# Two of eight gathered rows of V summed on VectorE instead of TensorE

**Profile.** How to read it: one execution, slowest core, us unless ns; L and a number is a source line. 1 busy time by engine, 2 the same in 40 slices (tenths; PEclk the granted TensorE clock), 3 DMA queues, 4 the chain that set the end, 5 groups by cost and what they waited for, 6 DMA issues and landing times.

```text
span 1149.1 us, 11228 instructions
## 1 busy us (share of the span) xinstructions
PE 1001.0 (87%) x3303; PEld 538.0 (47%) x3303; DVE 641.8 (56%) x1484; ACT 273.1 (24%) x741; POOL 533.0 (46%) x589
## 2 busy tenths in 40 slices
PE   4899989999999788787977878878788999999998
PEld 4768665856554233232323323333235645575454
DVE  6356676796774774865776756844444044211522
ACT  3013232122131120111133111110112273215340
POOL 1301000667777777777777777777760012000100
PEclk9899999989999989899998998989989999999999
DMA  9998564999999999999999999999999543234400
GB/s 343 318 377 294 201 236 184 322 350 409 409 409 410 413 413 411 412 413 413 410 413 414 410 413 414 412 411 413 414 410 343 208 147 95 81 119 147 147 1 37
DMA packets 123697, 361.75 MB, mean 315 GB/s; under 512 B 13464, under 2 KB 20256, under 8 KB 123520
## 3 DMA queue, kind: packets, MB, share of 16 engines
q0 software_dynamic: 76000, 276.39, 61.1%
q1 hardware_dynamic: 45008, 82.97, 20.5%
q10 hardware_dynamic: 2640, 1.81, 0.5%
HBM read 360.08 MB, written 1.05 MB: 314 GB/s over the span
## 4 chain that ended last, share of the span: by engine, by line
PE 50%; DMA 21%; POOL 15%; issue 7%; DVE 4%; ACT 2%; SPq 1%; POOLq 0%; DVEq 0%; ACTq 0%
PE bank L1536 14%; PE bank L1492 13%; DMA R<-in_peer_u,ids 9%; POOL wring L769 8%; PE bank L1256 8%; DMA wring<-in_peer_u,ids 6%; POOL R L769 3%; DMA wring<-in_peer_v,ids 3%; PE bank L1305 2%; PE bank L1246 2%; PE bank L1237 2%; DMA wring<-in_w_in 2%; DMA modb<-in_peer_u,ids 2%; POOL modb L769 2%; POOL hT L769 1%
## 5 line engine op out<-in xcount | busy, mean ns | idle before, releaser
L1492 PE MATMUL bank<-wring,R 128*128 128x512 f32 x496 | 242.7, 645 | 51.3 <-ACT R L998 43.3
L2079 DVE CUSTOM_DVE_ANT_0 wring<-wring,bank 128x1024 f32<-128x1024 f32 x160 | 195.2, 1220 | 143.7 <-DMA wring<-in_peer_u,ids 143.3
L1492 PEld LDWEIGHTS bank<-wring,R 128*128 128x128 f32 x496 | 98.2, 204 | 193.3 <-issue 138.1
L769 POOL DMA_INDIRECT wring<-in_peer_v,ids x160 | 152.9, 955 | 55.7 <-issue 40.0
L769 POOL DMA_INDIRECT wring<-in_peer_u,ids x160 | 151.0, 944 | 52.1 <-issue 44.1
L1536 PE MATMUL bank<-wring,hT 128*128 128x512 f32 (+1 forms) x384 | 167.4, 588 | 3.0 <-ACT R L1187 2.5
L808 POOL TENSOR_SCALAR small<-small 128x2 f32<-128x2 f32 (+3 forms) x16 | 3.1, 193 | 316.3 <-ACTq L865 172.6
L1492 PE MATMUL bank<-R,modb 128*128 128x512 f32 x192 | 104.2, 705 | 40.2 <-ACT modb L998 40.1
L1536 PEld LDWEIGHTS bank<-wring,hT 128*128 128x128 f32 x384 | 71.1, 190 | 83.8 <-issue 79.6
L1492 PEld LDWEIGHTS bank<-R,modb 128*128 128x128 f32 x192 | 42.1, 225 | 102.3 <-issue 52.8
L2079 DVE CUSTOM_DVE_ANT_0 modb<-modb,bank 128x1024 f32<-128x1024 f32 x48 | 58.6, 1222 | 43.8 <-DMA modb<-in_peer_u,ids 43.8
(11 more groups left out here) (308 smaller groups left out, 1287.1 us busy)
## 6 DMA issues: line engine op xcount, KB each, us to landing
wring<-in_w_in SPq DMA_DIRECT2D x12, 2048.0 KB, 12.6
wring<-in_ada_w SPq DMA_DIRECT2D x8, 2048.0 KB, 13.4
wring<-in_w_out SPq DMA_DIRECT2D x6, 2048.0 KB, 10.3
wring<-in_ada_w SPq DMA_DIRECT2D x8, 1024.0 KB, 14.8
wring<-in_peer_wq SPq DMA_DIRECT2D x2, 2048.0 KB, 8.0
wring<-in_w_in SPq DMA_DIRECT2D x4, 1024.0 KB, 10.4
wring<-in_w_in SPq DMA_DIRECT2D x2, 1792.0 KB, 12.8
wring<-in_peer_u,ids POOLq DMA_INDIRECT x160, 11.1
```

The source lines that it names most:

```text
L769: pool.indirect_dma_start(dst, None, table, bass.IndirectOffsetOnAxis(index, 0)).then_inc(landed, 16)
L1492: last = pe.matmul(pb[half][:, :], diag[b][:, s, :], v_place(n, b, s)[:, half * 512:(half + 1) * 512], start=False, stop=closing and s == ...
L2079: dve.tensor_tensor_reduce(row, row, h_psum(t), 1.0, 0.0, ALU.mult, ALU.add, a8[:, b, s:s + 1]).then_inc(u_free, 1)
```

**Old kernel.**

- time, median of 3 runs: 1150.45 us (1149.31 to 1152.9)
- the profiled execution's own time: 1150.86 us
- its span: 1149.1 us
- busy in the span: PE / DVE / ACT / POOL: 1001.0 / 641.8 / 273.1 / 533.0 us
- products U x row on DVE (L2079), one: 1.22 us
- matmul of a diagonal with half a row of V (L1492): x496 records from `wring`, mean 645 ns
- indirect gather issued by POOL (L769), one: 0.94 to 0.96 us
- software-issued DMA (the gathers): 276.39 MB, 61.1% of 16 engines' span

**Reference program.**

```python
def block(args):
    xb, ib, gb = args
    ub = jnp.take(u_tab, ib, axis=0)
    a = jnp.einsum('td,ted->te', xb, ub, preferred_element_type=jnp.float32)
    w = gb * jax.nn.gelu(a, approximate=False)
    vb = jnp.take(v_tab, ib, axis=0)
    return jnp.einsum('te,ted->td', w.astype(vb.dtype), vb)
...
x = x + g2 * peer(h2, peer_wq[l], peer_subkeys[l], peer_u[l], peer_v[l])
```

**Modification.** A new constant SUMMED = 2. From group 8 on (counted from 0), for rows 0 and 1 of V of each group but the last, VectorE computes `summed = row * weight + summed` in SBUF (`summed` is the unused second half of `hrow`), placed ahead of its products for rows 3 and 4 of the group that follows. TensorE and ScalarE's diagonals handle rows 2 to 7. GpSimd then waits for VectorE's semaphore, not TensorE's, before it loads those two places again. The sum of tile 0 is gated and added to `xrow` in two extra operations; that of tile 1 enters the closing sum of the last group. One loop of VectorE over two pieces is written out. TensorE's zeroing matmuls read `modb` instead of `hrow`.

```diff
+SUMMED = 2
 def v_rows(n, s):
-    if 0 < n < DEEP or n > DEEP:
-        pool.wait_ge(v_free, (n - (1 if n < DEEP else 2)) * GROUP + s + 1)
+    before = n - (1 if n < DEEP else 2)
+    if n > DEEP and before >= DEEP and s < SUMMED:
+        pool.wait_ge(v_summed, (before - DEEP) * SUMMED + s + 1)
+    elif 0 < n < DEEP or n > DEEP:
+        pool.wait_ge(v_free, weighted_before(before) + weighted_rows(before).index(s) + 1)
...
 def peer_group(n, b, t, pair=None, closing=False):
-    for s in range(CLOSING if closing else GROUP):
+    for i, s in enumerate(weighted_rows(n)):
         rows_landed(pe, v_landed, n, b, s, pair)
-        pe.wait_ge(diag_ready, n * GROUP + s + 1)
+        pe.wait_ge(diag_ready, weighted_before(n) + i + 1)
...
+def sum_row(n, b, s, pair, start):
+    dve.wait_ge(weights_ready, n + 1)
+    rows_landed(dve, v_landed, n, b, s, pair)
+    row, weight = v_place(n, b, s), w8[:, b, s:s + 1]
+    if start:
+        chain.link(dve.tensor_scalar(summed, row, weight, None, ALU.mult))
+    else:
+        chain.link(dve.scalar_tensor_tensor(summed, row, weight, summed, ALU.mult, ALU.add))
+    dve.sem_inc(v_summed, 1)
...
         for s in range(GROUP):
+            row = s - 3
+            if 0 <= row < SUMMED and not (isinstance(n, int) and n <= DEEP):
...
+                sum_row(n - 1, (b + 1) % 2, row, ...
+            if isinstance(n, int) and n == NG // NT and s == 6:
+                chain.link(dve.tensor_tensor(summed, summed, modb[:, 5, :], ALU.mult))
+                chain.link(dve.tensor_tensor(xrow[:, 0, :], xrow[:, 0, :], summed, ALU.add))
             product(n, b % 2, s, t, k * (GPP // 2) + b // 2)
...
-        if s == CLOSING:
-            chain.link(dve.tensor_scalar(total, total, w8[:, 1, s:s + 1], None, ALU.mult))
-        else:
-            chain.link(dve.scalar_tensor_tensor(total, v_place(n, 1, s), w8[:, 1, s:s + 1], total, ALU.mult, ALU.add))
+        before = summed if s == CLOSING else total
+        chain.link(dve.scalar_tensor_tensor(total, v_place(n, 1, s), w8[:, 1, s:s + 1], before, ALU.mult, ALU.add))
```

More of the change, by code:

```diff
@@ L447, in v_place, with weighted_before, weighted_rows @@
             return second_v[s] if second(n, b) else vgat[:, s, :]
+        def weighted_before(n):
+            if isinstance(n, int) and n < DEEP:
+                return n * GROUP
+            return n * (GROUP - SUMMED) + DEEP * SUMMED
+        def weighted_rows(n):
+            if isinstance(n, int) and n < DEEP:
+                return range(GROUP)
+            if isinstance(n, int) and n == NG - 1:
+                return range(CLOSING)
+            return range(SUMMED, GROUP)
         def rows_landed(eng, sems, n, b, s, pair=None):
@@ L573, in program @@
         v_free = sem("v_free")
+        v_summed = sem("v_summed")
         exp_gate = sem("exp_gate")
@@ L991, in gelu, with diagonals @@
                 act.activation(g8[:, b, :], a8[:, b, :], ACT.Gelu).then_inc(gelu_ready, 1)
-            def diagonals(n, b, first=False, rows=GROUP):
+            def diagonals(n, b, first=False):
                 act.wait_ge(weights_ready, n + 1)
-                for s in range(rows):
-                    if not first:
-                        act.wait_ge(v_free, (n - 2) * GROUP + s + 1)
+                for s in weighted_rows(n):
+                    if isinstance(n, int) and n < DEEP:
+                        if not first:
+                            act.wait_ge(v_free, weighted_before(n - 2) + s + 1)
+                    elif s >= SUMMED:
+                        act.wait_ge(v_free, (n - 2) * (GROUP - SUMMED) + DEEP * SUMMED + s - SUMMED + 1)
                     act.activation(diag[b][:, s, :], ident, ACT.Copy, scale=w8[:, b, s:s + 1]).then_inc(diag_ready, 1)
@@ L1048, in piece @@
                         gelu(k * GPP + b, b % 2)
-                        diagonals(k * GPP + b, b % 2, first and b < 2, CLOSING if last and b == GPP - 1 else GROUP)
+                        diagonals(k * GPP + b, b % 2, first and b < 2)
                     if early is not None and 0 < GPP * early + b <= len(late_router()):
@@ L1503, in _ @@
                     pe.wait_ge(zeros_set, 1)
+                    drained(pe, ("ada", 11))
                 for half in range(2):
                     pb = claim(pe, ("peer", t, half))
-                    pe.matmul(pb[:, :], zeros, hrow[:, t, half * 512:(half + 1) * 512], start=True, stop=False,
+                    pe.matmul(pb[:, :], zeros, modb[:, 5, half * 512:(half + 1) * 512], start=True, stop=False,
                               skip_group_check=True)
@@ L2097, in second_head @@
                     chain.wait()
+            summed = hrow[:, 1, :]
+            def sum_row(n, b, s, pair, start):
[7 more added lines that the diff above has]
+                dve.sem_inc(v_summed, 1)
             def piece(k, t, next_piece, first=False, finish=None, awaited=()):
@@ L2104, in piece @@
                     for s in range(GROUP):
+                        row = s - 3
+                        if 0 <= row < SUMMED and not (isinstance(n, int) and n <= DEEP):
+                            if isinstance(n, int) and n == DEEP + 1 and row == 0:
+                                await_rows(1)
+                            sum_row(n - 1, (b + 1) % 2, row, (k * GPP + b - 1) // 2 if isinstance(k, int) else k * (GPP // 2) + (b - 1) // 2,
+                                    isinstance(n, int) and n - 1 in (DEEP, NG // NT) and row == 0)
+                        if isinstance(n, int) and n == NG // NT and s == 6:
+                            chain.link(dve.tensor_tensor(summed, summed, modb[:, 5, :], ALU.mult))
+                            chain.link(dve.tensor_tensor(xrow[:, 0, :], xrow[:, 0, :], summed, ALU.add))
                         product(n, b % 2, s, t, k * (GPP // 2) + b // 2)
@@ L2156, in _ @@
             piece(1, 0, True, awaited=[("sc", 0, 3)] + [("sc", 1, g) for g in range(4)])
-            with dve.Fori(2, half) as k:
-                chain.loop(k - 2, 42)
+            for k in range(2, half):
                 piece(k, 0, True)
-                chain.end_loop(half - 2)
             release_rows(0)
@@ L2174, in _ @@
             with dve.Fori(half + 1, PIECES - 1) as k:
-                chain.loop(k - (half + 1), 42)
+                chain.loop(k - (half + 1), 42 + GPP * SUMMED)
                 piece(k, 1, True)
```

**Outcome.** New time over old: 1.0045, so close to no change.

The changed kernel takes 1155.28 us (median of 10 runs, 1154.57 to 1160.62) beside 1150.28 us for the kernel before on the same chip. The ratio is 1.0045, with a 95% interval of 1.0032 to 1.0059: it is slower by 5.0 us. The profiled execution of after has a span of 1152.5 us and a time of its own of 1154.31 us.

What follows compares the result with a forecast made beforehand. The prediction took the gathers to bound the stage: removed work 0 us, added sums 0 us, and 15 us of held issues against 13.5 us of POOL's slack about 1 us, giving 1151.5 us; range 1147.5 to 1166 us.

Steps and rivals of the forecast that it cites:

- the stage is set by the gathers: In the stretch the change touches, gathers set the time: DMA share 1.03 at 412 GB/s, PE busy 80.69 of 100 us.
- TensorE's relief: Removing 2 of 8 rows' matmuls per group from PE does not end the stage, so 0 us.
- VectorE's added 2.6 us a group: 46 sums of about 1.29 us on DVE, 20 us in all; DVE goes from 69% to about 82% busy, keeps up.
- the danger: On POOL, a gather's issue just after a DVE operation with two SBUF inputs took 1.99 us, ordinarily 0.93; sums are alike.
- The step that was mis-sized: On POOL, 46 x 0.32 = 15 us held about uses up the 13.5 us of slack and costs about 1 us.
- a quarter of its length: Assumed time one DVE sum holds POOL's issue: 0.32 us each, 15 us over 46 sums.
- the range: Forecast kernel time between 1147.5 and 1166 us.
- the case called likeliest: Whole kernel's time within 0.3% of before, chance 0.55; slower had 0.39 and faster 0.06.
- a held issue gets out of the way of the next sum: A held issue moves POOL out of the next DVE sum's way, which keeps the holds short; no separate size given.

**Why the prediction was right in kind and short in size.**

The main cause of the 5.0 us is GpSimd, held while it issues the gathers. The issues that began between 391.8 and 885 us were held 4.65 us in all before the change and 22.54 us after it, and the last gather left 18.0 us later, counted from a point ahead of the change. When the new sums took one operand from PSUM instead of SBUF (so that all but the last of the rows summed were left out), and nothing else was changed, 8.56 us were held and the kernel took 1151.51 us (1.0008 of before, 0.9998 to 1.0017) instead of 1155.28 us.

- That the stage is set by the gathers, and that TensorE's relief is worth nothing, was right. With six rows on TensorE and no sums at all the kernel took 1151.56 us, no faster than before (1150.93 us on that chip).
- That VectorE's added 2.6 us a group would not cost by themselves was right. The kernel whose sums read PSUM had the same load, VectorE busy 78.29 us of 100, and by its interval lost at most 2 us.
- That the danger was an issue held by operations with two inputs in SBUF was right, read from one issue of 1.99 us in the trace of before. The Trainium skill, page "SBUF — State Buffer", section "Who interferes with whom", states that "A DVE instruction with two SBUF inputs contends with a GpSimd instruction that reads SBUF". By that rule the sums hold issues if GpSimd reads the row numbers, which lie in SBUF, as it issues; the trace agrees with the rule: 36 of the 44 sums held an issue. The same section of the Trainium skill says that `tensor_tensor` was not seen to stall DMA. Here an operation of this kind held a gather's issue by 1.0 us (the issue at 660.20 us in the trace of the changed kernel), and the measurement decides. The Trainium skill, same page, section "SBUF: two separate sides", says that whichever of the two starts first gets the shared ports for its whole instruction, while the other is blocked. The trace of the changed kernel differs: the sum at 607.99 us began 0.29 us after an issue and inside it, both took their ordinary time, and none of the 44 sums took more than 1.28 us.
- The step that was mis-sized is the sum of what is held and what is absorbed: 15 us held, 13.5 us of lead to absorb it, about 1 us left. The holding by one sum came out as taken, a quarter of its length or 0.32 us, but the quarter was an assumption that no row had shown, so this was in part luck. 46 sums were counted; two of them are the first steps, which only multiply, and the other 44 held 13.92 us. What was left out is the rest of VectorE: the change also moved the large operations of the choice of experts against the issues, and with all others they held 8.6 us instead of 4.65 us (in the changed kernel line 2013 of them alone held 3.1 us, where the same line had held 0.2 us before). So 17.9 us were added, not 15. GpSimd's lead absorbed 13.0 us (the last gather's flight fell from 22.5 to 9.5 us), and 17.9 - 13.0 = 4.9 us stayed, where about 1 us was forecast. The time lay within the range; the case called likeliest, no change within 0.3%, did not come.
- The argument that a held issue gets out of the way of the next sum was right, and is part of why less than half of each sum was lost. In the changed kernel the second sum of a group began 2.6 us after the first in 13 groups; these 13 sums held 0.13 us each on average, the other 31 0.39 us. With each sum done twice, the second of each pair held 0.06 us on average, the first 0.33 us. It did not keep all of them short: eight sums held an issue for more than 0.9 us. That VectorE's other work between two groups moves the sums against the issues again is my reading, which no run isolates.

**What to carry to other kernels.**

Where GpSimd issues the DMAs that set the time, price a VectorE operation by its inputs, not only by its length: one with two inputs in SBUF can hold an issue until it ends, while of 44 sums that took an operand from PSUM none did. The sign to look for is an issue record longer than its fellows, and the latency of the gathers shows how much lead is left to absorb it. Relief for an engine that waits anyway is worth nothing, even when it is large; here a quarter of TensorE's matmuls with V from the ninth group on.

**What the runs showed of the hardware.**

- An issue has a sensitive point some 0.13 us after its start, at which an operation of VectorE with two inputs in SBUF holds it until that operation ends. In the trace of the changed kernel the issue that began at 608.94 us took 1.13 us, 0.19 over, under a sum that ended at 609.27; the issue of 611.61 took 1.08, 0.14 over, under one that ended at 611.88. The trace of before has an issue of 1.99 us that began at 411.11, under an operation that ended at 412.29 (1.05 over, which puts the point at 411.24). An issue past that point isn't held by such an operation: with a sum that began 0.29 us after it, the issue of 607.70 took 0.94 us.
- A fast operation with a single input in SBUF did hold issues. The sum's first step, which multiplies alone and takes 0.73 us for 1024 columns against 1.28, made the issue beside it take 1.27 us though that had begun 0.42 us earlier (timeline of after, POOL and DVE):

```profile
402.24 1.27 POOL L785 DMA_INDIRECT early<-in_peer_v,ids  x1 [0.30 <-issue]
...
402.66 0.73 DVE L2130 TENSOR_SCALAR hrow<-R,small 128x1024 f32<-128x1024 f32 x1
```

So this kind reaches a later part of the issue too. There were two such operations in that trace, and they held 0.46 us in all.
- GpSimd's rhythm of 1.24 us an issue and the queues' 1.27 us a gather (524 KB at 412 GB/s) differ by only 2.5%. So a lead of 13 us takes the whole stage to build, and 0.03 us more per issue turns the one limit into the other.
